# A bidirectional mLSTM/GLA encoder on eight cores: finer waits for the first scores, an earlier turn of the last head, and a last product cut into three pieces

## The chip, the cores and the metric

The kernel runs on the 8 cores of one Trainium2 chip. No core talks to another: each computes one tile of 128 tokens of the output, and recomputes for its sequence what it needs (six tiles exist, so two cores repeat the work of two others). The metric is the device time of the slowest core in microseconds (us), lower is better. Three runs of the kernel before gave 854.19, 855.33 and 856.83 us, median 855.33.

In each core TensorE (PE) multiplies matrices from SBUF into PSUM banks, VectorE (DVE) and ScalarE (ACT) work on both memories, GpSimd (POOL) works on SBUF alone, and the sync engine (SP) issues every DMA. Each engine takes its own instructions in order, and they wait for one another by semaphores.

## The reference

Two sequences of 512 and 256 tokens (width 1024) go through two layers with the same weights: an mLSTM mixer and a SwiGLU, then a GLA mixer and a SwiGLU. Every mixer runs forward and backward over the tokens. Cut to what the change touches:

```python
def _mlstm_mixer(h, w_in, b_gate, head_g, w_out):
    proj = h @ w_in                      # q, k, v, o and the gates
    ...
    hs = _rmsnorm(h_f + h_b, head_g)     # per head, over its 256 values
    y = _merge_heads(hs) * jax.nn.sigmoid(o)
    return y @ w_out

def _swiglu(h, w_gu, w_down):
    g, u = jnp.split(h @ w_gu, 2, axis=-1)
    return (jax.nn.silu(g) * u) @ w_down

for i in range(2):
    x = x + mixer_i(_rmsnorm(x, norm_mix_g[i]))
    x = x + _swiglu(_rmsnorm(x, norm_ffn_g[i]), ffn_w_gu[i], ffn_w_down[i])
return _rmsnorm(x, norm_final_g)
```

## The kernel before

**Products.** The work is float32, done with three products of a faster 32-bit format: each operand is split into a rounded part and a rest (`hi` and `lo`), and `three` issues hi by hi, hi by lo and lo by hi into one PSUM bank. The weights come as 101 slots of up to 128 by 2048 values. For every slot SP loads it into a ring of buffers `raw`, ACT rounds it to `w_hi` (L728), DVE subtracts for `w_lo` (L1118), and PE uses it (`by_feature`, `by_token`, all matmuls recorded at L335). The function `split(n)` stands in the queues of both ACT and DVE, and a slot counts as split when DVE has done its part.

**The first scores.** The mLSTM values v are computed by `by_token` into banks 0 to 3, one token tile a bank. ACT evicts each bank to `v_hi` (L816) and DVE to `v_lo` (L1237). Then `maxima(0)` makes two products into banks 4 and 5, from which ACT makes eight exponentials (`decays(0)`, L835). `scores(0)` writes the first head's scores into banks 0 to 3, three products a bank, and the output gate's slot 9 follows into banks 4 and 5, once the eight exponentials have read them (`exp_done`).

**A head.** For each of four heads PE computes scores, the output gate's slot and eight outputs; DVE divides each by its normalizer (`finish`, L1265 to L1279) into `hs`. When the last backward output of a token tile is finished, ACT squares it (L859), takes the inverse root (L862, L865) and scales the four tiles of `hs` (L868, `head_norm`). PE turns them to features (`turn`, 8 transposes, L478), DVE multiplies by the gate (`gated`, L1288), ACT rounds to `hA_hi` (`y_high`, L848), and POOL makes `hA_lo` (L1608), or DVE for the last two chunks (L1305). The turn of heads 0 to 2 lies among the next head's outputs; the last head's has only the output projection to lie in.

**The output projection** has four slots, 13 to 16. The product with a slot goes over eight chunks of the features, six matmuls each, and chunks 0 to 5 are those of heads 0 to 2. `turn(3)` stands after chunk 5 of slot 13, and chunks 6 and 7 wait for its result:

```python
by_feature(S_OUT + i, [2 + 2 * i % 4, 2 + (2 * i + 1) % 4], h_of[0], 0 if i == 0 else None, y_lo_ready,
           (lambda: turn(NH - 1)) if i == 0 else None, 5)
```

The split of slot 14 stands last in this stretch on both engines: on ACT after `head_norm(3)` and the last two `y_high`, on DVE after `gated(3)` and the last two `hA_lo`. SP reloads `xT` and then slots 15 on, each when its buffer is free; slot 17 takes the buffer of slot 14, so it waits for that split. Slot 20 also waits for `turn(3)`, as its buffer lies on a tile that the turn reads.

**The end.** The last SwiGLU's down product adds up in banks 4 and 5, 512 columns each. In its last slot (`g == PAIRS - 1`) the 6 products of bank 4 come first, then the 6 of bank 5. DVE adds each bank to `x_own` (L1557), ACT squares it with a sum (L998), POOL multiplies it by the final gain into `y_tok` (L1674), DVE adds the two sums (L1567), ACT takes logarithm and exponential (L1005, L1009), and ACT and DVE scale half of `y_tok` each (L1098, L1600). SP stores the halves.

Of the kernel before, what the change touches and what calls it, by code (L numbers as in the profile page):

```python
# [11 lines left out]
P = 128  # L12
# [5 lines left out]
NH = 4  # L18
# [86 lines left out]
PIECES = [(d, j) for d in range(2) for j in range(TT)]  # L105

FIRST = ((0, 1), (1, 2), (2, 4), (4, 6), (6, 8))
FIRST_OF = [next(i for i, (a, b) in enumerate(FIRST) if a <= k < b) for k in range(KC)]
# [11 lines left out]
def build(nc, x_in, consts_in, pad_in, w_gate_in, w_in, a2_in, final_in, y_out):  # L120
    with ExitStack() as ctx:
# [19 lines left out]
        head_sq, head_rstd = sb("head_sq", [P, 2, TT]), sb("head_rstd", [P, 2, TT])  # L141
        own_sq, own_rstd = sb("own_sq", [P, 3, 4]), sb("own_rstd", [P, 3, 4])

# [76 lines left out]
        def gain(c0, c):  # L221
# [52 lines left out]
            sem("a1_lo_ready"))  # L274
        y_gained, y_made = sem("y_gained"), [sem(f"y_made{i}") for i in range(2)]
        y_stored, first_half_down = sem("y_stored"), sem("first_half_down")

# [7 lines left out]
        def _(sp):  # L285
# [25 lines left out]
            for n in range(S_OUT + 2, S_GATE1 + 1):  # L311
                if n == S_SIX + NSIX - 1:
                    sp.wait_ge(tr_ready, 2 * NH)
                load_slot(n)
# [18 lines left out]
        def _(pe):  # L333
# [103 lines left out]
            def scores(h):  # L437
                pe.wait_ge(qk_lo_ready, 2 * (h + 1))
                if h == 0:
                    pe.wait_ge(v_taken, 8)  # L440
                    pe.wait_ge(v_low_taken, 8)
                else:
                    pe.wait_ge(exp_done, 8 * (h + 1))
                for j in range(TT):
                    if h and j == 2:
                        pe.wait_ge(fin_done, 8 * h - 2)
                    cs = slice(j * P, (j + 1) * P)
                    three(bank[j][:, :], (qk_hi[:, 1, cs], qk_lo[:, NH + h, cs]), (qk_hi[:, 0, :], qk_lo[:, h, :]),
                          True, True).then_inc(st_ready, 1)
# [53 lines left out]
            for i in range(4):  # L503
                if i == 0:
                    pe.wait_ge(fin_done, 8 * NH - 2)
                if i == 1:
                    pe.wait_ge(y_ready, 2 * NH - 2)
                if i >= 2:
                    pe.wait_ge(x_added, 2 * i - 2)
                by_feature(S_OUT + i, [2 + 2 * i % 4, 2 + (2 * i + 1) % 4], h_of[0], 0 if i == 0 else None, y_lo_ready,  # L510
                           (lambda: turn(NH - 1)) if i == 0 else None, 5)
            for b in range(2):
# [164 lines left out]
            for p in range(PAIRS + 2):  # L677
# [17 lines left out]
                if p >= 2:  # L695
# [4 lines left out]
                    hi, lo = w_parts(n, 2, D)  # L700
                    for cb in range(2):
                        c5 = slice(cb * 512, (cb + 1) * 512)
                        for i in range(2):
                            cs = slice(i * P, (i + 1) * P)
                            last = three(bank[4 + cb][:, :], (a1_hi[:, g % 2, cs], a1_lo[:, g % 2, cs]),
                                         (hi[:, i, c5], lo[:, i, c5]), g == 0 and i == 0, g == PAIRS - 1 and i == 1)
                        if g == PAIRS - 1 and cb == 0:
                            last.then_inc(first_half_down, 1)
                    last.then_inc(slot_done, 1)
# [3 lines left out]
        def _(act):  # L713
# [136 lines left out]
            def head_norm(h):  # L850
# [15 lines left out]
                act.wait_ge(hrstd_done, h + 1)  # L866
                for t in range(TT):
                    S.mul(hs[h % 2][:, t, :], hs[h % 2][:, t, :], head_rstd[:, h % 2, t:t + 1]).then_inc(hsn_done, 1)  # L868
# [21 lines left out]
            y_high(2)  # L890
            y_high(3)
            head_norm(NH - 1)
            y_high(KC - 2)
            y_high(KC - 1)
            split(S_OUT + 1)

# [193 lines left out]
            log_exp_table()  # L1090
            for i in range(2):
                act.wait_ge(xo_added, 3 + i)
                own_square(2, i, x_own[:, i * 512:(i + 1) * 512])
            act.wait_ge(osum_done, 2)
            own_inverse(2, slice(0, 1), D)
            act.wait_ge(orstd_done, 4)
# [5 lines left out]
        def _(dve):  # L1102
# [188 lines left out]
            for h in range(NH):  # L1291
# [5 lines left out]
                for i in range(8):  # L1297
                    finish(h, i)
                    if i == 5 and h:
                        gated(h - 1)  # L1300
            gated(NH - 1)
            for c in (KC - 2, KC - 1):
# [3 lines left out]
                                ).then_inc(y_lo_ready, 1)  # L1306
            split(S_OUT + 1)

# [269 lines left out]
            for p in range(PAIRS + 2):  # L1578
# [20 lines left out]
            dve.wait_ge(y_gained, 2)  # L1599
            V.tensor_scalar(y_tok[:, 512:D], y_tok[:, 512:D], own_rstd[:, 2, 0:1], None, ALU.mult).then_inc(y_made[1], 1)  # L1600
# [3 lines left out]
        def _(pool):  # L1604
# [65 lines left out]
            pool.wait_ge(final_loaded, 16)  # L1670
            for i in range(2):
                cs = slice(i * 512, (i + 1) * 512)
                pool.wait_ge(xo_added, 3 + i)
                G.tensor_tensor(y_tok[:, cs], x_own[:, cs], g_final[:, cs], ALU.mult).then_inc(y_gained, 1)  # L1674

# [122 lines left out]
```

## Time and profile before

| what | value |
|---|---|
| median of three runs | 855.33 us |
| time of the profiled execution | 854.94 us |
| its span on the slowest core, core 5 | 853.1 us |
| span on the other seven cores | 850.3 to 851.7 us |
| PE busy | 832.0 us, 98% |
| DVE, ACT, POOL busy | 467.3, 373.3, 118.1 us |
| granted TensorE clock, cores 0 and 2 | 0.998 |
| granted TensorE clock, the other cores | 0.995 or 0.996 |
| DMA over the span | 129 GB/s |

The profile is one execution, and its details are those of the slowest core unless another is named. The 1.8 us between the span and the execution's time lie before the first and behind the last instruction. PE is busy for 98% of the span. The times of a timeline count from the first instruction of the core.

### The profile page before, as it was taken

How to read it: one execution, taken by the hardware profiler on the slowest of the kernel's cores; microseconds unless marked ns; L12 is line 12 of the kernel's file. 1: busy time of each engine (PE TensorE's matmuls, PEld its weight loads, DVE VectorE, ACT ScalarE, POOL GpSimd, SP SyncE). 2: the span in 40 equal slices, each digit the busy share in tenths (PEclk: the TensorE clock that was granted, in tenths of full speed). 3: DMA queues.
4: the chain of work that ended last, by engine and by line, in shares of the span. 5: the costliest groups of instructions: out<-in, count | busy, mean ns of one | idle time of the engine just before them, and what ended most of it. 6: DMA issues, size and time to landing. Idle time of an engine off the chain costs nothing.

```text
span 853.1 us, 9397 instructions; the slowest of 8 cores (850.3 to 853.1 us)
## 1 busy us (share of the span) xinstructions
PE 832.0 (98%) x3752; PEld 676.5 (79%) x3752; DVE 467.3 (55%) x625; ACT 373.3 (44%) x494; POOL 118.1 (14%) x129
## 2 busy tenths in 40 slices
PE   8899999999999999999999999999998999899996
PEld 7688878888787888888888888888886888778885
DVE  3773358886563332343332333344458964788985
ACT  4532357776434222231112222233246445787775
POOL 2201044433220011110000111111100010100001
PEclk9999999999999999999999999999999999999998
DMA  7424220004822222223222222210076412899991
GB/s 224 171 88 136 79 81 14 37 1 143 300 101 98 99 99 99 75 71 126 100 99 97 100 80 79 69 69 1 1 230 237 149 57 96 258 333 343 344 342 53
DMA packets 17899, 110.47 MB, mean 129 GB/s; under 512 B 2112, under 2 KB 2624, under 8 KB 5696
## 3 DMA queue, kind: packets, MB, share of 16 engines
q1 hardware_dynamic: 17856, 109.87, 37.7%
q8 instruction: 30, 0.49, 0.2%
q14 instruction: 13, 0.11, 0.1%
HBM read 109.34 MB, written 0.52 MB: 129 GB/s over the span
## 4 chain that ended last, share of the span: by engine, by line
PE 94%; DVE 2%; DMA 2%; ACT 1%; SPq 1%; issue 1%; POOL 0%; ACTq 0%; DVEq 0%
PE bank L335 92%; DMA xT<-in_x 2%; DVE w_lo L1158 1%; SPq L299 0%; PE bank L478 0%; POOL own_lo L1608 0%; PE bank L692 0%; DVE ht L1131 0%; DVE w_lo L1118 0%; ACT w_hi L728 0%; PE bank L590 0%; ACT w_hi L775 0%; PE bank L657 0%; DVE x_own L1557 0%; DVE sq_sum L1125 0%
## 5 line engine op out<-in xcount | busy, mean ns | idle before, releaser
L1118 DVE TENSOR_TENSOR w_lo<-raw,w_hi 128x2048 fp32r<-128x2048 f32 (+1 forms) x98 | 221.7, 2266 | 160.2 <-ACT w_hi L728 159.3
L728 ACT CAST w_hi<-raw 128x2048 fp32r<-128x2048 f32 (+1 forms) x99 | 185.2, 1872 | 110.3 <-PE bank L335 110.2
L335 PE MATMUL bank<-hB_hi,w_hi 128*128 128x512 f32 x392 | 155.3, 396 | 0.0
L335 PE MATMUL bank<-hB_lo,w_hi 128*128 128x512 f32 x392 | 154.7, 395 | 0.0
L335 PE MATMUL bank<-hB_hi,w_lo 128*128 128x512 f32 x384 | 151.5, 395 | 0.0
L919 ACT ACTIVATE silu<-silu 128x512 f32<-128x512 f32 x22 | 13.9, 633 | 171.8 <-DVE silu L1340 171.8
L335 PEld LDWEIGHTS bank<-hB_hi,w_hi 128*128 128x128 f32 x392 | 73.8, 188 | 17.5 <-issue 0.2
L335 PEld LDWEIGHTS bank<-hB_lo,w_hi 128*128 128x128 f32 x392 | 73.8, 188 | 17.3 <-issue 0.2
L335 PEld LDWEIGHTS bank<-hB_hi,w_lo 128*128 128x128 f32 x384 | 72.3, 188 | 16.9
L335 PE MATMUL bank<-hA_hi,w_hi 128*128 128x512 f32 x200 | 80.6, 403 | 5.2 <-DVE w_lo L1158 2.2
L335 PE MATMUL bank<-hA_hi,w_lo 128*128 128x512 f32 x200 | 79.5, 397 | 0.0
L335 PE MATMUL bank<-hA_lo,w_hi 128*128 128x512 f32 x200 | 79.4, 397 | 0.0
L1340 DVE TENSOR_TENSOR silu<-bank,rstd 128x512 f32<-128x512 f32 x22 | 15.2, 692 | 112.2 <-PE bank L335 107.6
L335 PE MATMUL bank<-a_hi,w_lo 128*128 128x512 f32 x176 | 69.4, 395 | 0.0
L335 PE MATMUL bank<-a_hi,w_hi 128*128 128x512 f32 x176 | 69.4, 395 | 0.0
L335 PE MATMUL bank<-a_lo,w_hi 128*128 128x512 f32 x176 | 69.4, 395 | 0.0
L1608 POOL TENSOR_TENSOR a_lo<-prod,a_hi 128x512 fp32r<-128x512 f32 x22 | 28.4, 1296 | 278.2 <-ACT a_hi L912 278.2
L335 PE MATMUL bank<-w_hi,own_hi 128*128 128x512 f32 x128 | 51.4, 402 | 4.8 <-issue 2.7
L335 PEld LDWEIGHTS bank<-hA_hi,w_hi 128*128 128x128 f32 x200 | 37.9, 189 | 16.8 <-DVE w_lo L1158 3.6
L335 PE MATMUL bank<-w_hi,own_lo 128*128 128x512 f32 x128 | 50.5, 395 | 0.0
L335 PE MATMUL bank<-w_lo,own_hi 128*128 128x512 f32 x128 | 50.4, 394 | 0.0
L335 PEld LDWEIGHTS bank<-hA_hi,w_lo 128*128 128x128 f32 x200 | 38.0, 190 | 9.0
(226 smaller groups left out, 1274.9 us busy)
## 6 DMA issues: line engine op xcount, KB each, us to landing
raw<-in_w SPq DMA_DIRECT2D x95, 1024.0 KB, 6.9
xT<-in_x SPq DMA_DIRECT2D x7, 512.0 KB, 8.8
raw<-in_w SPq DMA_DIRECT2D x6, 256.0 KB, 12.7
raw<-in_w_gate SPq DMA_DIRECT2D x2, 512.0 KB, 8.0
raw<-in_w SPq DMA_DIRECT2D x2, 512.0 KB, 3.5
raw<-in_w SPq DMA_DIRECT2D x4, 128.0 KB, 5.1
xT<-in_x SPq DMA_DIRECT2D x2, 256.0 KB, 4.4
w_a<-in_a SPq DMA_DIRECT2D x1, 512.0 KB, 5.4
```

The lines of the kernel that those rows point to most:

```text
L335: return nc.tensor.matmul(out, lhsT, rhs, start=start, stop=stop)
L728: S.copy(w_hi[at][:, 0:w], raw[i][:, 0:w]).then_inc(w_hi_ready, 1)
L919: S.activation(silu_0[:, n % 2, :], silu_0[:, n % 2, :], ACT.Silu).then_inc(silu_ready, 1)
L1118: V.tensor_tensor(w_lo[at][:, 0:w], raw[i][:, 0:w], w_hi[at][:, 0:w].bitcast(F32), ALU.subtract).then_inc(w_lo_ready, 1)
L1158: V.tensor_tensor(w_lo[slot][:, cs], raw[slot][:, cs], w_hi[slot][:, cs].bitcast(F32), ALU.subtract).then_inc(w_lo_ready if last else firs ...
L1340: V.tensor_tensor(silu_0[:, n % 2, :], bank[2 * (n % 3)][:, :], rstd[:, :], ALU.mult).then_inc(gate_scaled, 1)
L1608: return G.tensor_tensor(out, src, hi.bitcast(F32), ALU.subtract)
```

## The change

It has three parts.

*First scores.* `scores(0)` no longer waits for all eight evictions of v ahead of its first product, but ahead of bank j's products for the eviction of bank j.

*The last head's turn.* `turn(3)` stands after chunk 4 of slot 13. The split of slot 14 goes ahead of `head_norm(3)` on ACT and ahead of `gated(3)` on DVE. Of the four scalings of `hs` ACT keeps two, and DVE does the other two behind that split. Since slot 14's split no longer lies behind the turn, SP waits for the turn ahead of slot 19 instead of slot 20.

*The end.* The last slot's products go in pieces of 512, 256 and 256 columns, 6 products each. The third piece starts a sum of its own in bank 6, and what bank 5 held for it is added to `x_own` beforehand. DVE turns the first two sums of squares into a bias `rest_col`, so that ACT's logarithm takes the third sum alone. The gain of the second half moves from POOL to DVE.

```diff
+LAST_DOWN = ((0, 512), (512, 768), (768, D))
...
-                if n == S_SIX + NSIX - 1:
+                if n == S_SIX + NSIX - 2:
                     sp.wait_ge(tr_ready, 2 * NH)
...
             def scores(h):
                 pe.wait_ge(qk_lo_ready, 2 * (h + 1))
-                if h == 0:
-                    pe.wait_ge(v_taken, 8)
-                    pe.wait_ge(v_low_taken, 8)
-                else:
+                if h:
                     pe.wait_ge(exp_done, 8 * (h + 1))
                 for j in range(TT):
+                    if h == 0:
+                        pe.wait_ge(v_low_taken, TT + j + 1)
...
-                           (lambda: turn(NH - 1)) if i == 0 else None, 5)
+                           (lambda: turn(NH - 1)) if i == 0 else None, 4)
...
-                    for cb in range(2):
-                        c5 = slice(cb * 512, (cb + 1) * 512)
+                    for piece, (a, b) in enumerate(((0, 512), (512, D)) if g < PAIRS - 1 else LAST_DOWN):
+                        out = bank[4 + piece][:, 0:b - a]
                         for i in range(2):
...
-                for t in range(TT):
+                for t in range(TT if h + 1 < NH else 2):
                     S.mul(hs[h % 2][:, t, :], hs[h % 2][:, t, :], head_rstd[:, h % 2, t:t + 1]).then_inc(hsn_done, 1)
...
+            split(S_OUT + 1)
             head_norm(NH - 1)
             y_high(KC - 2)
             y_high(KC - 1)
-            split(S_OUT + 1)
...
-            for i in range(2):
-                act.wait_ge(xo_added, 3 + i)
-                own_square(2, i, x_own[:, i * 512:(i + 1) * 512])
-            act.wait_ge(osum_done, 2)
-            own_inverse(2, slice(0, 1), D)
+            for i, (a, b) in enumerate(LAST_DOWN):
+                act.wait_ge(last_added, i + 1)
+                own_square(2, i, x_own[:, a:b])
+            act.wait_ge(osq_done, squares[0])
+            act.wait_ge(rest_ready, 2)
+            S.activation(own_rstd[:, 2, 0:1], own_sq[:, 2, 2:3], ACT.Ln, bias=rest_col[:, 0:1], scale=1.0 / D
+                         ).then_inc(oln_done, 1)
...
+            split(S_OUT + 1)
+            dve.wait_ge(hrstd_done, NH)
+            for t in range(2, TT):
+                at_t = hs[(NH - 1) % 2][:, t, :]
+                V.tensor_scalar(at_t, at_t, head_rstd[:, (NH - 1) % 2, t:t + 1], None, ALU.mult).then_inc(hsn_done, 1)
             gated(NH - 1)
...
-            split(S_OUT + 1)
...
-            residual(0, 1, first_half_down)
-            residual(1, NSLOT)
-            own_sum(2)
+            last_residual(0)
+            last_residual(1)
+            V.tensor_tensor(x_own[:, 768:D], bank[5][:, 256:512], x_own[:, 768:D], ALU.add).then_inc(down_before, 1)
+            dve.wait_ge(down_before, 1)
+
+            dve.wait_ge(osq_done, NH + 4)
+            V.tensor_tensor(rest_col[:, :], own_sq[:, 2, 0:1], own_sq[:, 2, 1:2], ALU.add).then_inc(rest_ready, 1)
+            dve.wait_ge(rest_ready, 1)
+            V.tensor_scalar(rest_col[:, :], rest_col[:, :], 1.0 / D, EPS, ALU.mult, ALU.add).then_inc(rest_ready, 1)
+            last_residual(2)
+            dve.wait_ge(final_loaded, 16)
+            dve.wait_ge(last_added, 3)
+            V.tensor_tensor(y_tok[:, 512:D], x_own[:, 512:D], g_final[:, 512:D], ALU.mult).then_inc(y_gained_last, 1)
```

Here `last_residual(i)` waits for piece i and adds its bank to its columns of `x_own`, as L1557 did for a half.

VectorE's queue between the last output of head 3 (L1279, in the changed kernel L1285) and the first residual add (L1138, now L1144), before:

```order
L1279 SCALAR_TENSOR_TENSOR hs<-bank,den,hs 128x256 [waits fin_done,den_step]
L1288 SCALAR_TENSOR_TENSOR o_gate<-bank,consts,o_gate 128x512 [waits o_taken,tr_ready] x2
L1305 TENSOR_TENSOR hA_lo<-o_gate,hA_hi 128x512 [waits y_lo_ready,y_hi_ready] x2
L1118 TENSOR_TENSOR w_lo<-raw,w_hi 128x2048 [waits w_hi_ready]
L1138 TENSOR_TENSOR xT<-bank,xT 128x512 [waits x_back0,slot_done]
```

and changed:

```order
L1285 SCALAR_TENSOR_TENSOR hs<-bank,den,hs 128x256 [waits fin_done,den_step]
L1124 TENSOR_TENSOR w_lo<-raw,w_hi 128x2048 [waits w_hi_ready]
L1311 TENSOR_SCALAR hs<-hs,head_rstd 128x256 [waits hrstd_done]
L1311 TENSOR_SCALAR hs<-hs,head_rstd 128x256
L1294 SCALAR_TENSOR_TENSOR o_gate<-bank,consts,o_gate 128x512 [waits o_taken,tr_ready] x2
L1316 TENSOR_TENSOR hA_lo<-o_gate,hA_hi 128x512 [waits y_lo_ready,y_hi_ready] x2
L1144 TENSOR_TENSOR xT<-bank,xT 128x512 [waits x_back0,slot_done]
```

The split (`w_lo`) moved from the last place of this stretch to the first, and two scalings of `hs` follow it, ahead of the turn that PE waits for.

VectorE's queue at the end of the program, from the last split's follower `a_lo`, before:

```order
L1575 TENSOR_TENSOR a_lo<-bank,a_hi 128x256 [waits a1_hi_ready]
L1557 TENSOR_TENSOR x_own<-bank,x_own 128x512 [waits first_half_down]
L1557 TENSOR_TENSOR x_own<-bank,x_own 128x512 [waits slot_done]
L1567 TENSOR_TENSOR own_sq<-own_sq 128x1 [waits osq_done]
L1600 TENSOR_SCALAR y_tok<-y_tok,own_rstd 128x512 [waits y_gained,orstd_done]
```

and changed:

```order
L1611 TENSOR_TENSOR x_own<-bank,x_own 128x512 [waits down_piece]
L1611 TENSOR_TENSOR x_own<-bank,x_own 128x256 [waits down_piece]
L1615 TENSOR_TENSOR x_own<-bank,x_own 128x256
L1619 TENSOR_TENSOR rest_col<-own_sq 128x1 [waits osq_done,down_before]
L1621 TENSOR_SCALAR rest_col<-rest_col 128x1 [waits rest_ready]
L1611 TENSOR_TENSOR x_own<-bank,x_own 128x256 [waits slot_done]
L1625 TENSOR_TENSOR y_tok<-x_own,g_final 128x512 [waits last_added,final_loaded]
L1628 TENSOR_SCALAR y_tok<-y_tok,own_rstd 128x512 [waits y_gained_last,orstd_done]
```

The add of the third piece (the second row from L1611 with `slot_done`) stands behind `rest_col`, which waits for ACT's squares of the first two pieces.

## Rows read from the trace of the kernel before

**Rows 1.** Chain that ended last, in order of time: start, us, what.

```profile
212.41 440.23 PE bank L335 x1880
```

**Rows 2.** Cores: span and mean granted TensorE clock.

```profile
core 0: 851.7 us, clock 0.998
```

**Rows 3.** Timeline, TensorE: start, duration in us, instruction, count, idle time before and releaser.

```profile
112.52 0.47 PE L335 MATMUL bank<-qk_hi 128*128 128x512 f32 x1 [1.19 <-DVE v_lo L1237]
...
115.37 0.39 PE L335 MATMUL bank<-hA_hi,w_hi 128*128 128x512 f32 x1
```

**Rows 4.** Timeline, ScalarE, the eight exponentials of the first head.

```profile
111.48 3.46 ACT L835 ACTIVATE decay<-bank,cols 128x512 f32<-128x512 f32 x8
```

**Rows 5.** Timeline, TensorE, the last head's turn and the products behind it.

```profile
209.59 1.04 PE L478 MATMUL bank<-ident,hs 128*128 128x128 f32 x8
212.41 0.50 PE L335 MATMUL bank<-hA_hi,w_hi 128*128 128x512 f32 x1 [1.78 <-DVE hA_lo L1305]
...
217.67 0.39 PE L335 MATMUL bank<-hA_hi,w_hi 128*128 128x512 f32 x1
```

**Rows 6.** Windows, core 5: length; PE, PEld, DVE, ACT, POOL busy; granted clock; DMA.

```profile
214.00:216.00 2.00, 2.00 (x6) 1.62 (x5) 1.87 (x1) 0.10 (x1) 0.00 (x0) 0.50 0.94 397
```

**Rows 7.** Timeline, TensorE of core 0, the same place.

```profile
207.17 1.03 PE L478 MATMUL bank<-ident,hs 128*128 128x128 f32 x8
...
214.15 0.47 PE L335 MATMUL bank<-hA_hi,w_hi 128*128 128x512 f32 x1 [1.10 <-DVE w_lo L1118]
```

**Rows 8.** Timeline, core 5, the other engines around the last head's turn.

```profile
204.26 1.29 POOL L1608 TENSOR_TENSOR hA_lo<-o_gate,hA_hi 128x512 fp32r<-128x512 f32 x1 [2.79 <-ACT hA_hi L848]
...
205.51 1.28 POOL L1608 TENSOR_TENSOR hA_lo<-o_gate,hA_hi 128x512 fp32r<-128x512 f32 x1
...
206.25 0.51 ACT L868 ACTIVATE hs<-hs,head_rstd 128x256 f32<-128x256 f32 x1
...
210.23 1.41 DVE L1288 SCALAR_TENSOR_TENSOR o_gate<-bank,consts,o_gate 128x512 f32<-128x512 f32 x2 [5.65 <-PE bank L478]
...
214.13 2.29 DVE L1118 TENSOR_TENSOR w_lo<-raw,w_hi 128x2048 fp32r<-128x2048 f32 x1 [0.98 <-ACT w_hi L728]
```

**Rows 9.** Timeline, VectorE and GpSimd where both work on SBUF alone.

```profile
141.54 1.07 POOL L1608 TENSOR_TENSOR p_lo<-decay,p_hi 128x384 fp32r<-128x384 f32 x1
...
141.67 1.22 DVE L1255 TENSOR_TENSOR p_lo<-decay,p_hi 128x256 fp32r<-128x256 f32 x1
...
142.58 0.92 POOL L1608 TENSOR_TENSOR p_lo<-decay,p_hi 128x256 fp32r<-128x256 f32 x1
...
230.31 1.30 POOL L1608 TENSOR_TENSOR hB_lo<-ht,hB_hi 128x512 fp32r<-128x512 f32 x1 [8.80 <-ACT hB_hi L766]
...
230.81 1.07 DVE L1131 TENSOR_SCALAR ht<-xT,consts 128x512 f32<-128x512 f32 x1
```

**Rows 10.** Timeline (first row) and chain that ended last (the others), the end.

```profile
845.24 0.69 DVE L1557 TENSOR_TENSOR x_own<-bank,x_own 128x512 f32<-128x512 f32 x1 [2.16 <-PE bank L335]
...
846.64 0.70 DVE x_own L1557
...
847.37 0.73 ACT sq L998 x2
...
848.12 0.58 DVE own_sq L1567
...
849.29 0.72 ACT y_tok L1098
```

**Rows 11.** Timeline, the same small addition elsewhere, and GpSimd at the end.

```profile
752.55 0.15 DVE L1567 TENSOR_TENSOR own_sq<-own_sq 128x1 f32<-128x1 f32 x1
...
847.41 1.26 POOL L1674 TENSOR_TENSOR y_tok<-x_own,g_final 128x512 f32<-128x512 f32 x1
```

**Rows 12.** Groups of TensorE by line and shape: busy us, mean ns.

```profile
L335 PE MATMUL bank<-v_hi,p_hi 128*128 128x258 f32 x80 | 22.9, 286 | 0.0
...
L335 PE MATMUL bank<-v_tok,kt 128*128 128x256 f32 x32 | 7.6, 379 | 0.0
```

More of the change, by code:

```diff
@@ L142, in build @@
         own_sq, own_rstd = sb("own_sq", [P, 3, 4]), sb("own_rstd", [P, 3, 4])
+        rest_col = sb("rest_col", [P, 1])
         with ExitStack() as r:
@@ L274, in build @@
             sem("a1_lo_ready"))
-        y_gained, y_made = sem("y_gained"), [sem(f"y_made{i}") for i in range(2)]
-        y_stored, first_half_down = sem("y_stored"), sem("first_half_down")
+        y_gained, y_gained_last, y_made = sem("y_gained"), sem("y_gained_last"), [sem(f"y_made{i}") for i in range(2)]
+        y_stored, down_piece, down_before, last_added, rest_ready = (
+            sem("y_stored"), sem("down_piece"), sem("down_before"), sem("last_added"), sem("rest_ready"))
         block = ctx.enter_context(nc.Block())
@@ L700, in _ @@
                     hi, lo = w_parts(n, 2, D)
-                    for cb in range(2):
-                        c5 = slice(cb * 512, (cb + 1) * 512)
+                    for piece, (a, b) in enumerate(((0, 512), (512, D)) if g < PAIRS - 1 else LAST_DOWN):
+                        out = bank[4 + piece][:, 0:b - a]
                         for i in range(2):
                             cs = slice(i * P, (i + 1) * P)
[L705 to L708, printed above, removed]
+                            last = three(out, (a1_hi[:, g % 2, cs], a1_lo[:, g % 2, cs]), (hi[:, i, a:b], lo[:, i, a:b]),
+                                         (g == 0 or piece == 2) and i == 0, g == PAIRS - 1 and i == 1)
+                        if g == PAIRS - 1 and b < D:
+                            last.then_inc(down_piece, 1)
                     last.then_inc(slot_done, 1)
@@ L1090, in _ @@
             log_exp_table()
-            for i in range(2):
-                act.wait_ge(xo_added, 3 + i)
-                own_square(2, i, x_own[:, i * 512:(i + 1) * 512])
-            act.wait_ge(osum_done, 2)
-            own_inverse(2, slice(0, 1), D)
+            for i, (a, b) in enumerate(LAST_DOWN):
[5 more added lines that the diff above has]
+                         ).then_inc(oln_done, 1)
+            act.wait_ge(oln_done, inverses[0] + 1)
+            S.activation(own_rstd[:, 2, 0:1], own_rstd[:, 2, 0:1], ACT.Exp, scale=-0.5).then_inc(orstd_done, 1)
             act.wait_ge(orstd_done, 4)
@@ L1594, in _, with last_residual @@
                     split(FFN1_AT["dn", p - 2, 0] + 2)
-            residual(0, 1, first_half_down)
-            residual(1, NSLOT)
-            own_sum(2)
+            def last_residual(i):
+                a, b = LAST_DOWN[i]
+                if b < D:
+                    dve.wait_ge(down_piece, i + 1)
+                else:
+                    dve.wait_ge(slot_done, NSLOT)
+                V.tensor_tensor(x_own[:, a:b], bank[4 + i][:, 0:b - a], x_own[:, a:b], ALU.add).then_inc(last_added, 1)
+            last_residual(0)
[10 more added lines that the diff above has]
+            V.tensor_tensor(y_tok[:, 512:D], x_own[:, 512:D], g_final[:, 512:D], ALU.mult).then_inc(y_gained_last, 1)
             dve.wait_ge(orstd_done, 4)
-            dve.wait_ge(y_gained, 2)
+            dve.wait_ge(y_gained_last, 1)
             V.tensor_scalar(y_tok[:, 512:D], y_tok[:, 512:D], own_rstd[:, 2, 0:1], None, ALU.mult).then_inc(y_made[1], 1)
@@ L1670, in _ @@
             pool.wait_ge(final_loaded, 16)
[L1671 to L1674, printed above, removed]
+            pool.wait_ge(last_added, 1)
+            G.tensor_tensor(y_tok[:, 0:512], x_own[:, 0:512], g_final[:, 0:512], ALU.mult).then_inc(y_gained, 1)
 CORES = [(0, 0, 0), (0, 0, 1), (0, 1, 1), (0, 1, 0), (1, 0, 0), (1, 1, 0), (1, 0, 0), (1, 1, 0)]
```

## The prediction, made before the changed kernel was run

> **What bounds the kernel now.** I began with the chain that ended last. It is PE nearly everywhere, with one piece of 440 us of unbroken products from 212.41 on [rows 1]. So I went to the places where PE stands still, and the timeline shows two that the change touches. Before the first scores PE idles 1.19 us, released by the `v_lo` of the last token tile [rows 3]. After the last head's turn it idles 1.78 us, released by `hA_lo` [rows 5]. A third cost shows only in the granted clock. Behind the second idle stretch core 5 falls to 0.50, which is 1.2 GHz of 2.4, and makes 6 products in 2 us where nearly 9 are usual [rows 6]. Core 0 does not fall (mean clock 0.998, [rows 2]), but there PE idles again, 1.10 us, until slot 14's `w_lo` is there [rows 7]. On core 5 the slow clock hides that second wait. Last I read the engines around the turn [rows 8] and everything behind the last product, which no engine covers [rows 10].
>
> Unless said otherwise, times are those of before, and a product of 512 columns follows the one before it by 0.23 us: the twelve from 112.52 to 115.37 take 2.85 [rows 3], of which 0.08 is the slow first one.
>
> **First scores.** Of the four evictions only the last is late. The third ends one tile earlier, which is twelve products or 2.8 us. Idle began at 112.52 − 1.19 = 111.33. A queued product would start 0.16 sooner, its spacing being that much less than its duration, so the scores can start at 111.17. The fourth bank's products come nine later, at 113.25, and `v_lo` ends by 112.4. The wait vanishes, and taken alone that is worth 112.52 − 111.17 = 1.35 us.
>
> But what is late next? The twelve products now end their turn at 113.95, and slot 9 behind them waits for the eight exponentials, which end at 111.48 + 3.46 = 114.94 [rows 4]. ACT takes them in order behind the last `v_hi`, so they do not move. PE goes on at about 115.00 instead of 115.37. The first product after an idle stretch takes 0.5 instead of 0.4 [rows 5]. This leaves **0.28 us**. Bounds: 0 if the handover is slow, 1.35 if the exponentials hold nobody.
>
> **The last head's turn.** One chunk is 6 products, 1.39 us. PE could begin the turn at 209.59 − 1.39 = 208.20. It needs all four scaled tiles of `hs`.
>
> ACT is no problem. The moved split (about 1.9 us) goes into the pauses in which ACT waits for DVE's last outputs, and its own scalings start at 206.25 [rows 8] as before.
>
> DVE and POOL are the problem. DVE ended its last output at 210.23 − 5.65 = 204.58 and now starts the split of slot 14 there, 2.29 us long. At that time POOL makes two `hA_lo`, at 204.26 and 205.51, about 1.28 us each [rows 8]. [rows 9] show what such a meeting costs. DVE's `p_lo` at 141.67 ends 0.28 us after POOL's ends at 142.61, which is its whole work of 256 columns: it did not advance before. POOL's next one, recorded from 142.58, takes 0.92 us although it is narrower by a third than the one of 1.07; it stood until DVE's ended at 142.89. They take turns, one whole instruction each. A scaling such as `ht`, one input in SBUF, is held too: it ends at 231.88, 0.27 after POOL's at 231.61, and took 1.07.
>
> The Trainium skill has this as a rule (SBUF — State Buffer, section Who interferes with whom): a VectorE instruction with two SBUF inputs, or one in a two-port mode, and a GpSimd instruction exclude each other for a whole instruction, in order of issue. A reader without the rule and these rows would let DVE and POOL run side by side and get the second rival's time below.
>
> So by the rows: POOL's first ends at 205.55; DVE's split then runs 2.14 (2.29 less the 0.15 of lead that passed while waiting) to 207.69; POOL's second, 1.15, to 208.84; DVE's first scaling, 256 columns, 0.14 after that, the second 0.28 later, 209.26. The turn starts at about 209.32, **1.12 us later than its new place allows**, 0.27 earlier than before. Chunk 5 behind it needs POOL's second `hA_lo` at 208.84 and has it.
>
> From the turn to chunk 6 the chain (transposes, `gated`, `y_high`, `hA_lo`) is unchanged: 212.41 − 209.59 = 2.82 us. PE now fills 0.97 (transposes) + 1.39 (chunk 5) of it and idles 0.46 us instead of 1.78. Chunks 6 and 7 are twelve products, 2.78 + 0.10. Slot 14 starts 2.82 + 2.88 = 5.70 us after the turn, at 215.02, and its `w_lo` is long there.
>
> Before, slot 14's fourth product started at 217.67 [rows 5]; three spacings back, an undisturbed slot would have started at 216.98. Gain on core 5: 216.98 − 215.02 = **1.95 us**. On core 0 it started 214.15 − 207.17 = 6.98 after the turn [rows 7], 7.07 with the slow first product; gain 0.27 + 7.07 − 5.70 = 1.65 us. I take 1.95, as core 5 ended last.
>
> This takes for granted that the clock stays at 2.4 GHz. It fell after an idle stretch of 1.78 us, and it did not fall after those of 1.19 us at 111 [rows 3] or 1.10 us on core 0 [rows 7]. The new stretches are 1.12 and 0.46. If it falls, the price is what core 5 paid: from 212.41 to 217.67 it started 15 products in 5.26 us without a wait [rows 5], where 15 × 0.23 + 0.10 = 3.57 would do, so 1.7 us.
>
> SP: slot 17's load waited for the split of 14, to 216.42, and is now free at 207.7. It queues behind slots 15 and 16, whose user comes 48 products, 11 us, after slot 14. Slot 19's new wait for the turn ends at 210, while its predecessors still fill the queue. Zero; if it disturbed slot 15 by less than 4 us, still zero. In the 440 us behind it PE waits for nothing [rows 1], so what is gained here should arrive at the end.
>
> **The end.** The duration of a product falls from 0.395 to 0.286 from 512 to 258 columns [rows 12], 0.11 for 254 columns; twelve products of 256 take as long as six of 512 within 0.05 us. The chain before: second add at 846.64, squares 847.37, sum 848.12, logarithm and exponential to 849.26, scaling to 850.01 [rows 10]. One link is too long: the sum of two values took 0.58 us, elsewhere 0.15 [rows 11]. POOL was multiplying from 847.41 to 848.67, and the sum ended with it, the exclusion of [rows 9] again.
>
> After: first add ends 845.93 as before; its square with the read 0.73, to 846.69; second square, 256 columns, 0.51 (0.73 less 0.22 for half the columns), to 847.23. DVE has meanwhile added the second piece and the early part of the third (0.41 each, from 845.95 to 846.72), and **waits for ACT's second square**; queued behind that wait is the add of the third piece, whose product is ready at 846.65. Two small operations, 0.15 each and their handovers, to 847.60. POOL's only multiplication ends at 847.35 and no longer holds them. Then the third add 0.41, to 847.97; square 0.54, to 848.51; logarithm and exponential 0.56, to 849.09, instead of 849.29. Gain **0.20 us**. DVE's multiplication by the gain (0.69, from 848.0) ends before that. Bounds: +0.4 if the small ones cost 0.05, −0.3 if they cost 0.4 each, as POOL's overlap could make them. The stores are the same.
>
> **The sum.** 0.28 + 1.95 + 0.20 = 2.4 us. The profiled execution took 854.94, so 852.5; the median of three lies 0.39 higher, so 855.33 − 2.4 = **852.9 us**, 0.28% less. About 0.3%, or 2.6 us, is what a measurement of this kernel tells from no change.
>
> **The rivals.**
>
> *The ports cost nothing.* If DVE's split ran from 204.58 to 206.87 beside POOL and the scalings ended by 207.5, the turn would start at 208.20, and 1.12 us more is gained: 3.5 us, 851.8. For it: nothing in [rows 9]. It could come true partly, if POOL's pair ran earlier than in this profile.
>
> *The clock falls all the same.* Two idle stretches now stand 2.4 us apart and add up to 1.58 us, not far from 1.78. The 1.7 us come back: gain 0.7, 854.6. Against: each alone is shorter than ones that passed.
>
> *It does not do what it says.* The 0.28 and the 0.20 are small differences of long chains; if both are nothing, and a wait in the projection's later slots takes a part of the 1.95, about 1 us is left: 854.3.
>
> *Slower: the narrow products.* Nothing in the trace is exactly 256 columns wide in the fast format; 258 is. Ordinary float32 of 256 columns is made of two instructions of 0.379 instead of one of 0.286 [rows 12]: 0.42 us a product instead of 0.11. If 256 columns ran at that price, the twelve narrow ones would add 3.7 us behind which nothing hides, and 0.1 of the end's 0.2 would go: 855.33 + 3.7 − 2.3 = 856.7, slower by 0.2%; with the clock's fall, 858.2. It decides from 0.3 us a product on. The row is two columns wider, and I hold this unlikely.
>
> **How the numbers follow.** My forecast 0.58, no cost at the ports 0.12, the clock falls 0.12, no effect of the small parts 0.13, narrow products 0.05. The forecast lies 0.15 us inside the bound of 0.3%; with core 0's 1.65 instead of 1.95 further inside, with a luckier end outside. I give its 0.58 as 0.24 faster and 0.34 same. With the ports' rival: faster 0.36. Same 0.34 + 0.12 + 0.13 + half of the narrow products = 0.61. Slower 0.03. The range: down to the ports' rival less the chance of a larger end (851.5), up to the clock's (854.6) and the spread of three runs: 855.0.
>
> **What would show each step.** Right: no idle before the first scores, but one of about 0.9 us before slot 9, ended by ACT's L837 exponentials; DVE's L1124 split recorded at some 3.1 us beside POOL's L1636, POOL's second `hA_lo` at 3.3; an idle stretch near 1.1 before the turn and one near 0.5 behind; a granted clock of 1.00 throughout; the step L1619 at 0.15 us. Wrong: a turn that starts without a wait, a stretch of 0.50 near 210, products of 256 columns spaced by more than 0.2, or a new wait at slots 15 and 16.

## The result: 858.43 us, slower by 0.37%

| | before | changed |
|---|---|---|
| time, median of 7 runs | 855.33 us | 858.43 us |
| ratio, 95% interval | | 1.0037 (1.0021 to 1.0053) |
| span of the slowest core in the profiled execution | 853.1 us (core 5) | 855.7 us (core 6) |

The prediction said 852.9 us and put 0.03 on slower. Its range ended at 855.0. It is wrong by 5.5 us. In some executions the cores of one die run longer at a lower clock: the times here are medians of all executions, the ratios and their intervals leave those slow ones out.

Profile of the changed kernel: the chain that ended last, its long piece, which answers to [rows 1]. The columns are start, us, what.

```profile
212.53 441.91 PE bank L338 x1880
```

Behind the turn PE works without a pause as before, on the same 1880 products, but for 441.91 us instead of 440.23. And the 440.23 held products at the slow clock [rows 6]; the 441.91 hold none. Core 5, same windows as [rows 6], columns: stretch, length, PE busy and count, granted clock, DMA share, GB/s:

```profile
210.00:212.00 2.00, 1.60 (x8) 1.00 0.92 291
212.00:214.00 2.00, 2.00 (x10) 1.00 1.01 344
214.00:216.00 2.00, 2.00 (x10) 1.00 1.02 311
216.00:218.00 2.00, 2.00 (x10) 1.00 0.99 320
```

So the clock's fall is gone, on all eight cores here. What PE waits for on core 6 (total us, times, longest):

```profile
PE bank L338 <- DVE w_lo L1124: 1.4, 2, 0.8
...
PE bank L480 <- DVE hs L1311: 0.9, 1, 0.9
PE bank L338 <- ACT decay L837: 0.9, 1, 0.9
PE bank L338 <- DVE hA_lo L1316: 0.4, 1, 0.4
```

The waits of [rows 3], [rows 5] and [rows 7] (1.19 for `v_lo`, 1.78 for `hA_lo`, 1.10 for slot 14's `w_lo`) have become 0.9, 0.9 and 0.4. The three places, in the timeline of core 6 (start, us, engine, line). First scores, against [rows 3, 4]:

```profile
113.95 0.39 PE L338 MATMUL bank<-qk_hi,qk_lo 128*128 128x512 f32 x1
115.21 0.51 PE L338 MATMUL bank<-hA_hi,w_hi 128*128 128x512 f32 x1 [0.87 <-ACT decay L837]
...
111.71 3.45 ACT L837 ACTIVATE decay<-bank,cols 128x512 f32<-128x512 f32 x8
```

The last head's turn, against [rows 5, 8]:

```profile
209.65 1.09 PE L480 MATMUL bank<-ident,hs 128*128 128x128 f32 x8 [0.92 <-DVE hs L1311]
212.53 0.50 PE L338 MATMUL bank<-hA_hi,w_hi 128*128 128x512 f32 x1 [0.38 <-DVE hA_lo L1316]
215.44 0.40 PE L338 MATMUL bank<-hA_hi,w_hi 128*128 128x512 f32 x1
...
204.84 3.21 DVE L1124 TENSOR_TENSOR w_lo<-raw,w_hi 128x2048 fp32r<-128x2048 f32 x1
207.97 1.63 DVE L1311 TENSOR_SCALAR hs<-hs,head_rstd 128x256 f32<-128x256 f32 x2
...
204.60 4.58 POOL L1636 TENSOR_TENSOR hA_lo<-o_gate,hA_hi 128x512 fp32r<-128x512 f32 x2 [2.78 <-ACT hA_hi L850]
```

DVE's split takes 3.21 us where it took 2.29, and POOL's two low parts 4.58 us where they took 2.54 [rows 8]. The end, against [rows 10, 11]:

```profile
847.84 1.14 DVE L1611 TENSOR_TENSOR x_own<-bank,x_own 128x512 f32<-128x512 f32 x2 [2.21 <-PE bank L338]
...
848.95 0.27 PE L338 MATMUL bank<-w_hi,a_lo 128*128 128x256 f32 x1
...
849.99 0.16 DVE L1619 TENSOR_TENSOR rest_col<-own_sq 128x1 f32<-128x1 f32 x1 [0.69 <-ACT sq L1000]
850.18 0.15 DVE L1621 TENSOR_SCALAR rest_col<-rest_col 128x1 f32<-128x1 f32 x1
850.25 0.41 DVE L1611 TENSOR_TENSOR x_own<-bank,x_own 128x256 f32<-128x256 f32 x1
...
851.80 0.72 ACT L1104 ACTIVATE y_tok<-y_tok,own_rstd 128x512 f32<-128x512 f32 x1
```

The first two look as foretold, and the end gained about half of what was foretold. The loss is elsewhere. I measured the distance from the start of one 512-column product to the next, over each stage.
### The profile page after: what moved, and what is told of

Its sections match the earlier page's. It is cut to its first block, busy times and chain, and to the rows that moved or that the text cites. A ratio compares the mean times of both kernels' runs of the same rounds, so it can differ in the third digit from the quotient of the medians.

```text
span 855.7 us, 9418 instructions; the slowest of 8 cores (853.8 to 855.7 us)
## 1 busy us (share of the span) xinstructions
PE 835.7 (98%) x3758; PEld 675.1 (79%) x3758; DVE 471.1 (55%) x631; ACT 372.4 (44%) x494; POOL 119.5 (14%) x128
## 4 chain that ended last, share of the span: by engine, by line
PE 91%; DVE 3%; ACT 1%; DMA 1%; issue 1%; SPq 1%; POOL 0%; DVEq 0%; ACTq 0%
PE bank L338 90%; DMA xT<-in_x 1%; DVE w_lo L1164 1%; SPq L302 0%; DVE w_lo L1124 0%; ACT decay L837 0%; POOL own_lo L1636 0%; PE bank L480 0%; PE bank L694 0%; DVE ht L1137 0%; DVE o_gate L1294 0%; DVE hs L1282 0%; ACT w_hi L730 0%; DVE den L1274 0%; PE bank L592 0%
```

## The experiments

Two tables serve them all; each number is the median over the eight cores. The first is worked out from the starts of the products in the traces: mean distance in ns between products of 512 columns. q/k is 40 to 60 us (`hA` moving, `w` stationary), v 70 to 105 (`w` moving, `hA` stationary), out (the output projection) 222 to 250, gate/up 300 to 340 (`hB` moving), down 400 to 430 (`a_hi`, `a_lo` moving).

```
                       q/k     v    out  gate/up down    time us   ratio to before
before               232.4 232.4  232.4  232.4  232.4    855.33
changed              234.3 233.3  234.3  234.3  234.3    858.43   1.0037
e1 before, +32       234.3 233.3  234.3  234.3  234.3    859.63   1.0051
e2 before, +64       233.3 228.9  233.3  233.3  233.3    854.28   0.9994
e8 before, +96       233.3 233.3  233.3  233.3  233.3    857.21   1.0036
e3 changed, unmoved  232.3 232.3  232.4  232.4  232.4    855.17   0.9990
e4 changed, +64      233.3 228.9  233.3  233.3  233.3    853.61   0.9984
e5 scalings on ACT   232.4 232.4  232.4  232.9  232.9    851.88   0.9963
e6 everything +32    232.3 232.4  232.4  232.3  232.4    854.34   0.9999
e7 only hB.. +32     232.3 232.4  232.5  234.3  228.9    855.26   1.0009
e9 before, lows +32  228.9 233.3  229.1  231.6  228.9    849.71   0.9938
e10 e5 and lows +32  228.9 233.3  229.4  231.7  229.1    847.39   0.9914
e11 e5 and lows +64  231.1 233.3  231.3  232.0  231.1    849.58   0.9944
```

The second cuts the kernel where the change's parts lie, in us. A: from the transposes of the gate columns (65 us) to the first short products of the weighted sums (148 us), with the first scores in it. B: from there to ScalarE's 21st conversion of a weight slot (306), with the turn in it. C: to the 61st (734). D: to the 66th (752).

```
                       A       B       C       D    cores with D above 19
before               82.36  160.95  427.48   18.36    0 of 8
changed              82.48  160.10  430.45   18.39    2
e1 before, +32       82.76  161.72  430.45   19.17    4
e3 changed, unmoved  82.10  159.18  427.49   19.92    5
e5 scalings on ACT   82.12  158.07  428.11   19.92    5
e9 before, lows +32  82.24  159.63  424.91   18.38    1
e10 e5 and lows +32  81.96  156.89  424.96   18.38    1
```

### The move alone, and the change without it

e1 and e2 are the kernel before with an unused tile where `rest_col` would be; e3 and e4 are the changed kernel with another place for the column.

```
e1   +        filler = sb("filler", [P, 8])                      (32 bytes)
e2   +        filler = sb("filler", [P, 16])                     (64 bytes)
e3   -        rest_col = sb("rest_col", [P, 1])
     +        rest_col = own_sq[:, 2, 3:4]
e4   -        rest_col = sb("rest_col", [P, 1])
     +        rest_col = sb("rest_col", [P, 16])[:, 0:1]
```

> The kernel before, with one unused tile of 32 bytes a partition ahead of xT, which moves xT, hA, hB and everything behind them by 32 bytes, as rest_col does in the changed kernel. In the changed kernel each product of 512 columns follows the last by 234.3 ns where it was 232.4, in nearly every stage, and that is a loss of 5 to 6 us. Theory A (addresses: operands that start at an odd multiple of 32 bytes cost time in every product): about 860.5 us, 5 us slower than before, spacing 234.3. Theory B (something in the changed program's flow, its waits or its DMA, slows the products): 855.3, spacing 232.4. Theory C (the two programs were only measured in different conditions): 855.3.

> The kernel before with an unused tile of 64 bytes at the same place. Theory A1 (what counts is the start within 64 bytes): 855.3 us, spacing 232.4, as before. Theory A2 (any other placement costs, as the banks of the memory then meet in another way): about 858 to 861. Theories B and C: 855.3.

> The whole change, but rest_col is a free column of own_sq, so that no tile moves. Theory A: the prediction's sum comes true: 852.9 us, spacing 232.4, with the same three stalls as in the changed kernel (0.9 before slot 9, 0.9 before the turn, 0.4 behind it). Theory B: 858.4, spacing 234.3. Theory C: about 858 or anything, with the spacing not tied to the placement.

> The whole change with rest_col in a tile of 64 bytes, so that the tiles behind it move by 64 instead of 32. Theory A1: 852.9 us, spacing 232.4. Theory A2: 857 to 860. Theory B: 858.4.

e1: 859.63 us, ratio 1.0051 (1.0037 to 1.0066). An unused tile makes the kernel before slower by 4.6 us, more than the whole change did. Every stage's distance is the changed kernel's. That is theory A's time; its reason, the odd multiple of 32 bytes, does not stand up to e6 below. e3: 855.17, ratio 0.999 (0.9975 to 1.0005), distances as before. Its long piece of the chain:

```profile
211.54 438.58 PE bank L338 x1880
```

That is 3.3 us shorter than the changed kernel's 441.91: 1.8 ns for each of 1880 products. So the loss is the move's, shown from both sides. e2 gave 0.9994 (0.9984 to 1.0004) and e4 0.9984 (0.9971 to 0.9997): 64 bytes cost nothing in sum, but not because nothing happens. One stage gains 3.5 ns and the others lose 0.9. So theory A1 named about the right times, but not the distances (it wanted 232.4), and A2's times were too long. "A multiple of 64 bytes is neutral" would be the wrong lesson.

### What part of the move counts

e6 puts the 32 bytes ahead of the very first tile, so that all move together. e7 puts them just ahead of `hB_hi`, which also moves `a_lo` and the other tiles behind it, but not `hA`, `xT`, `a_hi` or the weights. e8 is e1 with 96 bytes.

```
e6   +        filler = sb("filler", [P, 8])
              raw = [sb(f"raw{i}", [P, SLOT]) for i in range(NRAW)]
...
e7   +        filler = sb("filler", [P, 8])
              hB_hi, hB_lo = sb("hB_hi", [P, KC, T], F32R), sb("hB_lo", [P, KC, T], F32R)
...
e8   +        filler = sb("filler", [P, 24])
```

> The kernel before with an unused tile of 32 bytes ahead of its very first tile, so that every tile moves by 32 bytes, the weight slots too, and none against another. Theory A, where a tile starts decides: as slow as the kernel in which only the tiles behind the small columns moved by 32 bytes, 859.6 us, products of 512 columns 234.3 ns apart or more. Theory B, what decides is how operands of a product lie against each other: they have not moved against each other, so the time is that of before, 855.1 us, spacing 232.4 ns.

> The kernel before with an unused tile of 32 bytes just ahead of hB_hi: hB_hi, hB_lo and the tiles behind them move by 32 bytes; xT, hA, a_hi, w_hi2, the weight slots 0 and 1 don't. Theory A, a product's own operands set its pace: the stages whose moving operand is hB (gate and up of the first feed-forward) go from 232.4 to 234.3 ns a product, those whose operands have not moved (down, the output projection) stay at 232.4; the kernel is some 2 to 3 us slower than before. Theory B, moving hA and xT made the whole difference: same time as before, 855.1.

> The kernel before with an unused tile of 96 bytes where the change has its column of 4, so that the tiles behind it move by 96 bytes. 32 gave 859.6 us and products 234.3 ns apart, 64 gave 854.3 and 233.3 (229.0 in one stage). Theory A, the place within 64 bytes decides: 96 acts as 32, 859 to 860 us, 234.3 ns. Theory B, the distance itself decides, in a pattern over more than 64 bytes: another spacing than 234.3 ns, anywhere from 229 to 236, and a time that goes with it (1 ns of spacing is some 2.4 us).

e6 gave 854.34, ratio 0.9999 (0.999 to 1.0008), every stage as before. The long piece of the chain of e1, and then of e6, 1868 products each:

```profile
215.55 439.07 PE bank L336 x1868
```

```profile
214.71 435.58 PE bank L336 x1868
```

**Where a tile starts does not matter. Where operands lie against each other does.** This settles e6 for its theory B.

e7 shows whose operands count. Its time, 855.26, looks as if nothing had happened, which its theory B expected. The stages say otherwise. Gate and up (`hB` moved, `w` not) go to 234.3 ns, as in e1, while q/k and v, whose operands did not move, stay. That is theory A's mechanism, though its time, 2 to 3 us slower, did not come. And the down products, of whose two moving operands only `a_lo` has moved, go to 228.9, which neither theory had. A loss and a gain cancel. The down products of one core (core 1), the first and the ninth in a window: before, then e1, then e7.

```profile
399.84 0.39 PE L335 MATMUL bank<-a_hi,w_hi 128*128 128x512 f32 x1
...
401.70 0.39 PE L335 MATMUL bank<-a_hi,w_lo 128*128 128x512 f32 x1
```

```profile
400.00 0.40 PE L336 MATMUL bank<-a_hi,w_hi 128*128 128x512 f32 x1
...
401.88 0.39 PE L336 MATMUL bank<-a_hi,w_lo 128*128 128x512 f32 x1
```

```profile
400.04 0.39 PE L336 MATMUL bank<-a_hi,w_lo 128*128 128x512 f32 x1
...
401.87 0.39 PE L336 MATMUL bank<-a_lo,w_hi 128*128 128x512 f32 x1
```

Eight distances take 1.86, 1.88 and 1.83 us. A recorded duration (0.39, 0.40) shows none of this; only starts do.

e8 gave 857.21, ratio 1.0036 (1.0023 to 1.0049), at 233.3 ns. That is its theory B: 96 is not 32, so the place within 64 bytes is not the rule.

The kernels moved at the place of `rest_col` say the same as e6 from within. Slot 62, in the second layer at some 720 us, multiplies `own_hi` and `own_lo` with `w_hi2` and `w_lo2`, and a move of 32, 64 or 96 bytes there moves all four together. After a run-in of up to seven products its products are 226.7 ns apart on core 1, before and in e1, e2 and e8 alike (227, 226 and 227 ns repeat). The neighbour, slot 61, multiplies the same two tiles with `w_hi` 1 and `w_lo` 1, which stay. At its end, mean over the cores, it goes from 233.5 ns to 233.3, 229.0 and 232.8, and its rhythm changes too: on core 1 before has seven distances that repeat, e1 three (231, 232, 237). Nor does a stage's distance follow what the other engines do: on core 1 of before each 10 us between 260 and 550 us has a mean between 232.3 and 232.6 ns.

### The turn: GpSimd and VectorE

e5 is e3 with all four scalings on ScalarE, as in the kernel before; VectorE only splits.

```
-                for t in range(TT if h + 1 < NH else 2):
+                for t in range(TT):
...
-            dve.wait_ge(hrstd_done, NH)
-            for t in range(2, TT):
-                at_t = hs[(NH - 1) % 2][:, t, :]
-                V.tensor_scalar(at_t, at_t, head_rstd[:, (NH - 1) % 2, t:t + 1], None, ALU.mult).then_inc(hsn_done, 1)
```

> The change without its move of tiles (the column for the rest is a spare column of own_sq), and with all four scalings of the last head's hidden state on ScalarE, as before the change; VectorE does its half of the split of the next slot and no scaling. In the changed kernel VectorE's split took 3.21 us beside GpSimd's second low part (3.33 us) and its two scalings ended at 209.598, the turn beginning at 209.652; ScalarE's own work was over earlier. Theory A, the shared work of VectorE and GpSimd holds the turn: with the scalings on ScalarE the turn begins about 1.1 us earlier, and as the chunk behind it then waits for a low part that comes no sooner, about 0.5 us of this shows as idle time behind the turn; gain over the changed kernel without the move 0.5 to 1.1 us, so 854.1 to 854.7 against its 855.2. Theory B, the turn is held by something else: same time as the changed kernel without the move, 855.2, the turn where it was. Products of 512 columns stay 232.4 ns apart in both.

851.88 us, ratio 0.9963 (0.995 to 0.9976). The timeline of its core 4:

```profile
203.54 3.21 DVE L1124 TENSOR_TENSOR w_lo<-raw,w_hi 128x2048 fp32r<-128x2048 f32 x1
...
203.30 4.59 POOL L1632 TENSOR_TENSOR hA_lo<-o_gate,hA_hi 128x512 fp32r<-128x512 f32 x2 [2.78 <-ACT hA_hi L850]
...
205.30 1.71 ACT L870 ACTIVATE hs<-hs,head_rstd 128x256 f32<-128x256 f32 x4
...
210.07 0.50 PE L338 MATMUL bank<-hA_hi,w_hi 128*128 128x512 f32 x1 [0.40 <-DVE hA_lo L1312]
```

The two still hold each other, 3.21 and 4.59 us, but nobody waits for it: no idle time before the turn is left, and the 0.4 behind it stays. Stretch B falls by 1.1 us, from 159.18 to 158.07. That is theory A at its upper end: the half that I expected to show again behind the turn did not, because POOL's second low part, done at 203.30 + 4.59 = 207.89, came ahead of the chunk that needs it, which started at 208.04. The measured time fell by more than B did, by 2.3 us from e3's ratio to e5's, where theory A had 0.5 to 1.1. Only 1.1 us of that is explained; the rest stays open.

### Placing the low halves

If operands' places can cost 1.9 ns a product, they can also pay. In e7 the low half alone had moved, and its stage was the fastest of all.

```
+            fill_a, hA_lo = sb("fill_a", [P, 8], F32, r), sb("hA_lo", [P, KC, T], F32R, r)
...
+        fill_b = sb("fill_b", [P, 32])
+        hB_hi, fill_c = sb("hB_hi", [P, KC, T], F32R), sb("fill_c", [P, 8])
+        hB_lo, fill_d = sb("hB_lo", [P, KC, T], F32R), sb("fill_d", [P, 24])
...
+            fill_e, a_lo = sb("fill_e", [P, 8], F32, r), sb("a_lo", [P, FB, T], F32R, r)
```

e9 does this to the kernel before, e10 to e5's. e11 has 16 columns in `fill_a`, `fill_c` and `fill_e`, and 16 in `fill_d`.

> The kernel before with the low halves of the three big operands (hA_lo, hB_lo, a_lo) 32 bytes further from their high halves; behind each region unused bytes fill up to 128, so that every other tile keeps its place within 128 bytes. With hB moved whole by 32 bytes, the gate and up products were 234.3 ns apart, and the down products, whose a_lo alone had moved, 228.9 ns instead of 232.4. Theory A, a product's pace follows from how its own operands lie against each other, and a low half 32 bytes off gives the short rhythm: the gate, up, down and output projection products all come to 228.9 ns; 3.5 ns over the 1880 products of the long stretch is 6.6 us, so 848.5 us against 855.1. Theory B, the 228.9 ns of the down products came from something else that the move of hB brought: products 232.4 ns apart and 855.1 us.

> The change without its column tile, with the scalings on ScalarE (this ran at 851.9 us), and the low halves of hA, hB and a 32 bytes further from their high halves, all else kept within 128 bytes. Theory A, the operands' places and the change's gains add up: 851.9 less 6.6 us is 845.3, products 228.9 ns apart in the output projection and the first feed-forward, and the places of the change (idle 0.9 ahead of the first weighted sum, none before the turn, 0.4 behind it) as they were. Theory B, faster products only make the engines that feed them late: new idle time of TensorE between slots, and a time of 848 us or more. Theory C, the placement does nothing by itself: 851.9.

> As the kernel before it, with the low halves 64 bytes instead of 32 further off. Theory A, any offset between high and low halves breaks the slow rhythm: 228.9 ns again, some 845 us. Theory B, each offset has its own rhythm, as moves of 32, 64 and 96 bytes of all these tiles had (234.3, 233.3, 233.3 ns): another spacing than 228.9, between 229 and 234 ns, 845 to 855 us, 1 ns being 1.9 us over the long stretch. Without a mechanism for the rhythm I take B for likelier, and no number within it.

e9: 849.71, ratio 0.9938 (0.9922 to 0.9954), 5.3 us less than before with no instruction changed. e10: **847.39 us, ratio 0.9914 (0.9898 to 0.993)**, faster than both kernels, by 7.7 and 11.0 us. The long pieces of e9 and e10:

```profile
213.50 432.28 PE bank L338 x1868
```

```profile
209.33 434.98 PE bank L341 x1880
```

Theory A holds in kind but was too large: q/k, down and the output projection came to 228.9 to 229.4, but gate and up only to 231.6 where I wanted 228.9. Hence 849.7 and not 848.5, and in e10 847.4 and not 845.3. The v stage lost 0.9. e10's theory B fell: its idle times around the first scores and the turn are those of e5. e11 gave 849.58, ratio 0.9944 (0.9924 to 0.9964), and 231 to 232 ns: its theory B, another distance for another offset.

The three kernels move more than the low halves, and I had taken that for harmless. `fill_b` shifts `w_hi2`, `w_lo2` and `hB_hi` by 128 bytes against the tiles that stay, and with the later fillers `a_lo` lies 288 bytes further from `a_hi` in e9, not 32. A shift of 128 bytes does count: slot 62, whose two `own` tiles stayed while `w_hi2` and `w_lo2` moved by it, ends at 226.7 ns a product before and at 232.8 in e9, mean over the cores. So gate and up differ from q/k in e9 by this shift of `hB` as well, which may be why they stopped at 231.6; no run separates it.

### Where the rest of the gain went

e3 has the change's gains and not its loss, and yet its time fell by some 0.9 us (by the ratio) and not by 2.4. The second table shows one place: D, on 5 of 8 cores. PE of e3, core 1 and then core 0, windows as above:

```profile
740.00:744.00 4.00, 4.00 (x19) 1.00 0.99 290
744.00:748.00 4.00, 2.23 (x12) 0.93 1.01 304
748.00:752.00 4.00, 4.00 (x13) 0.65 0.97 342
```

```profile
740.00:744.00 4.00, 4.00 (x18) 1.00 1.00 270
744.00:748.00 4.00, 2.84 (x16) 1.00 0.99 314
748.00:752.00 4.00, 3.29 (x13) 1.00 0.98 345
```

Both cores idle 1.4 us there, as before the change:

```profile
746.97 0.47 PE L338 MATMUL bank<-w_hi,own_hi 128*128 128x512 f32 x1 [1.43 <-issue]
747.28 0.51 PE L338 MATMUL bank<-w_lo,own_hi 128*128 128x512 f32 x1
747.59 0.63 PE L338 MATMUL bank<-w_hi,own_lo 128*128 128x512 f32 x1
```

Behind the idle time core 1 falls to 1.2 GHz (0.65 is the window's mean) and makes products of 0.63 us; core 0 does not. D takes 19.93 there instead of 18.36, of which 0.33 comes back in the next stretch, up to the 91st conversion (71.21 instead of 71.54 us): 1.2 us. In the profiled execution of before no core fell here. So of the 2.0 us gained by 306 us (A 0.26, B 1.77), cores that fell kept 0.8. I did not test why some cores fall: the idle time is the same in both.

But the fall is not shown to be the change's doing. Kernels with every instruction of before have it too: D is above 19 us on 4 cores in e1, 5 in e2, 3 in e6 and 1 each in e7, e8 and e9. So other executions of before may well have it, and how much of the missing 1.5 us it explains stays open. Over the executions behind e3's ratio, the mean span of a core fell from 851.4 us (before, 26 executions) to 849.7 (e3, 9), 1.7 us, while the time, which goes by the slowest core, fell by 0.9. So the cores on average gained nearly twice what the slowest one did.

## Why the prediction was wrong, point by point

- **The step that failed** is in its first paragraph of times, and it was not argued: "a product of 512 columns follows the one before it by 0.23 us". I took this for a constant of the kernel, costed the new column at nothing without saying so, and carried 440 us of products over unchanged. It moved by 1.9 ns in most stages, which 0.23 does not even resolve. Some 3250 products of 512 columns have a start in the trace of one core. e1 prices it at +4.6 us; the rest of the change, from e1 to the changed kernel, is 858.43 − 859.63 = −1.2. So a term that the sum does not hold was larger than all that it holds.
- First scores, 0.28: right. A falls by 0.28 from e1 to the changed kernel and by 0.26 from before to e3. The stall moved to the exponentials, 0.87 as against "about 0.9".
- The turn, 1.95 (1.65 on core 0): right. From e1 to the changed kernel B falls by 1.62, from before to e3 by 1.77; core 5 of before alone, at 161.21, would give 2.03. The waits came at 0.92 and 0.38 (foretold 1.12 and 0.46), and slot 14 starts 215.44 − 209.65 = 5.79 behind the turn (5.70).
- The port cost, 1.12: right, and e5 priced it at 1.1 by taking it off the path. DVE's split took 3.21 us where the sum had it from 204.58 to 207.69, 3.11. The trace agrees with the rule of the Trainium skill that the prediction named (SBUF — State Buffer, section Who interferes with whom).
- SP's queue at zero, no new wait at slots 15 and 16: right.
- The end, 0.20: the sign was right, the size not. From the start of the first add to the end of the last scaling it takes 851.80 + 0.72 − 847.84 = 4.68 us, as against 850.01 − 845.24 = 4.77 [rows 10]: 0.09. The small operations cost 0.16 and 0.15 as said. The missing 0.1 is spread over the handovers: 0.05 up to the end of the second square, 0.03 from there to the end of the third add, 0.02 between the last square and the scaling. The narrow products followed each other by 0.12 us (from the starts between 847.63 and 848.95), so the slower rival's mechanism did not occur.
- "The clock falls all the same": not near 210. But the argument for this was weak: it weighed the length of single idle stretches, and before the change cores 0 and 2 idled the same 1.78 us behind the turn as the other six and did not fall. The clock fell near 747 instead, where I had not looked, for 1.2 us (that rival had 1.7), on 2 of 8 cores of the changed kernel and 5 of e3's, and in kernels with the instructions of before as well. "What is gained here should arrive at the end" was wrong for the cores that fell.
- The rival that was slower, at 856.7, was the wrong one. None of my rivals had to do with where tiles lie.

The sum by the traces (second table): A +0.12, B −0.85, C +2.97, D +0.03, and +0.4 in what follows; with the products ahead of A, some 140 from 30 us on by 1.9 ns or 0.3, this makes +3.0 us. Measured: +3.1.

## What to carry to other kernels

In this kernel, whose TensorE is busy 98% of the time, a new tile was an edit to nearly every product. So in one like it, compare the distance of starts before and after any change, to a tenth of a nanosecond and stage by stage. Where it moved, put the new tile in spare bytes or pad it until the large operands lie against each other as they did. Then use it the other way: moving the low halves gave more here (5.3 us in e9) than all the scheduling (about 3 us in e5). And look at every later idle stretch of TensorE for a fallen clock, not only at the one that was removed.

## What the runs showed of the hardware

- The distance between products of 512 columns in the faster 32-bit format (fp32r) (three in a group of two stationary and two moving operands) took stage means from 228.9 to 234.3 ns. It changed when the operands were moved against each other. A common move of all tiles changed nothing (e6).
- Under each mean lies a rhythm. Before, seven distances repeat (228, 230, 233, 241, 232, 231, 232 ns); at 228.9 it is three (226, 231, 230), one group; at +64 it is two (231, 236). So it is no fixed cost of one operand. The places do not settle it alone: with those of before, some cores run a long stretch at 233.3 (238 and 229 in turn) and others at 232.4 from the same program. C is 428.7 on cores 0 and 4, 427.5 on the others, so a core can lose 1.2 us by it. At 234.3 all cores agreed.
- Open: which pair of operands collides, and on what. Gate and up gave 231.6 in e9 where down gave 228.9; there `hB` had also moved by 128 bytes, and no run separates the two.
- VectorE and GpSimd alternate by whole instructions (3.21 and 4.58 us as against 2.29 and 2.54), and the loss was free once neither fed TensorE's next step.
